# Gate/up weights of a two-layer trunk loaded in 512 KB transfers in place of 1 MB

### What is the reference?

```python
def swiglu(h, w_gate, w_up, w_down):
    return (jax.nn.silu(h @ w_gate) * (h @ w_up)) @ w_down

def moe(h, router, w_gate, w_up, w_down):           # top 2 of 8 experts
    ...
    for e in range(N_EXPERTS):
        y = y + combine[:, e:e + 1] * swiglu(t, w_gate[e], w_up[e], w_down[e])

def reference(x, ...):                              # x: 512 tokens x 1024, float32
    h = x + mla(rmsnorm(x, ...), ...)               # latent attention
    h = h + swiglu(rmsnorm(h, ...), ...)            # FFN_DIM = 2816
    h = h + swa(rmsnorm(h, ...), ...)               # windowed attention
    h = h + moe(rmsnorm(h, ...), ...)               # EXPERT_DIM = 2048
    return rmsnorm(h, final_norm)
```

### Which lines change?

Each 1 MB tile of gate/up weights is loaded by two transfers of 512 KB (two of the tile's four blocks each; 4 KB in place of 8 KB contiguous in a partition). Each half has a semaphore of its own. ScalarE waits for each half, and signals `hi_g` after each 128x1024 copy and not after two; VectorE waits and signals `lo_g` after each 128x1024 subtraction; SyncE reloads each half on its own `lo_g` count. The other counts of `lo_g` are doubled to match. ScalarE's wait for `gu_done` moves ahead of the loop.

```diff
-        raw_g = [[sem(f"raw_g{i}{j}") for j in range(2)] for i in range(2)]
+        raw_g = [[[sem(f"raw_g{i}{j}{h}") for h in range(2)] for j in range(2)] for i in range(2)]
...
             def load_g(s, par, rows):
                 for i in range(2):
-                    sp.wait_ge(lo_g, s * 2 + (i + 1))
-                    sp.dma_start(f_rg[par][i][:, :, :], rows(i)).then_inc(raw_g[par][i], 16)
+                    for half in range(2):
+                        k = slice(2 * half, 2 * half + 2)
+                        sp.wait_ge(lo_g, s * 4 + (2 * i + half + 1))
+                        sp.dma_start(f_rg[par][i][:, k, :], rows(i)[:, k, :]).then_inc(raw_g[par][i][half], 16)
...
-                    sp.wait_ge(lo_g, 2 * FFN_TOTAL + 2)
+                    sp.wait_ge(lo_g, 4 * FFN_TOTAL + 4)
...
-                    pe.wait_ge(lo_g, s * 2 + 6)
+                    pe.wait_ge(lo_g, s * 4 + 12)
...
             def hi_gu(s, par):
 
+                act.wait_ge(gu_done, s * 2 + 2)
                 for i in range(2):
-                    act.wait_ge(raw_g[par][i], s * 8 + (16 - 8 * par))
-                    act.wait_ge(gu_done, s * 2 + 2)
-                    copy(f_hg[par][:, 4 * i:4 * i + 2, :], f_rg[par][i][:, 0:2, :])
-                    copy(f_hg[par][:, 4 * i + 2:4 * i + 4, :], f_rg[par][i][:, 2:4, :]).then_inc(hi_g, 1)
+                    for half in range(2):
+                        k = 4 * i + 2 * half
+                        act.wait_ge(raw_g[par][i][half], s * 8 + (16 - 8 * par))
+                        copy(f_hg[par][:, k:k + 2, :], f_rg[par][i][:, 2 * half:2 * half + 2, :]).then_inc(hi_g, 1)
...
-                        act.wait_ge(lo_g, 2 * FFN_TOTAL + 4)
+                        act.wait_ge(lo_g, 4 * FFN_TOTAL + 8)
...
-            dve.sem_inc(lo_g, 4)
+            dve.sem_inc(lo_g, 8)
...
             def lo_gu(s, par):
                 for i in range(2):
-                    dve.wait_ge(hi_g, s * 2 + (i + 1))
                     for j in range(2):
                         k = slice(4 * i + 2 * j, 4 * i + 2 * j + 2)
-                        last = lo_part(f_lg[par][:, k, :], f_rg[par][i][:, 2 * j:2 * j + 2, :], f_hg[par][:, k, :])
-                    last.then_inc(lo_g, 1)
+                        dve.wait_ge(hi_g, s * 4 + (2 * i + j + 1))
+                        lo_part(f_lg[par][:, k, :], f_rg[par][i][:, 2 * j:2 * j + 2, :], f_hg[par][:, k, :])\
+                            .then_inc(lo_g, 1)
```

### What does the profiler show before the change?

How to read it: one execution, slowest core, us unless ns; L and a number is a source line. 1 busy time by engine, 2 the same in 40 slices (tenths; PEclk the granted TensorE clock), 3 DMA queues, 4 the chain that set the end, 5 groups by cost and what they waited for, 6 DMA issues and landing times.

```text
span 1751.2 us, 27084 instructions
## 1 busy us (share of the span) xinstructions
PE 1586.2 (91%) x10218; PEld 1262.6 (72%) x10219; DVE 1045.3 (60%) x1524; ACT 868.3 (50%) x1375; POOL 80.2 (5%) x70
## 2 busy tenths in 40 slices
PE   7999999999999999999896996969959898989991
PEld 3455448999899998654485775758849898989781
DVE  3355435444654545278435874757738787877774
ACT  2344404343444444257413655655637676766662
POOL 1000000000000000014301000000000100010000
PEclk9999999999999999978996998989979999999996
DMA  6200123545364440200014775656768898987764
GB/s 226 109 0 1 75 117 144 192 168 192 122 224 167 160 168 18 100 1 1 1 65 173 272 282 184 249 212 229 270 249 330 320 370 327 356 327 268 272 244 170
DMA packets 54952, 321.90 MB, mean 184 GB/s; under 512 B 7760, under 2 KB 8656, under 8 KB 21072
## 3 DMA queue, kind: packets, MB, share of 16 engines
q1 hardware_dynamic: 50112, 307.54, 46.9%
q0 software_dynamic: 4752, 13.11, 2.2%
HBM read 312.24 MB, written 12.58 MB: 185 GB/s over the span
## 4 chain that ended last, share of the span: by engine, by line
PE 82%; DVE 6%; issue 5%; ACT 3%; DMA 3%; ACTq 0%; SPq 0%; DVEq 0%; POOL 0%; POOLq 0%
PE PS L523 19%; PE PS L524 19%; PE PS L525 19%; PE PS L626 3%; PE PS L715 3%; PE PS L573 2%; PE PS L807 2%; PE PS L609 2%; PE PS L538 2%; PE PS L687 2%; DMA raw_gu<-in_moe_gu 2%; PE PS L660 2%; PE PS L792 1%; PE PS L793 1%; PE PS L837 1%
## 5 line engine op out<-in xcount | busy, mean ns | idle before, releaser
L523 PE MATMUL PS<-hi_gu,xT_hi 128*128 128x256 f32 x1728 | 501.0, 290 | 19.2 <-issue 19.2
L525 PE MATMUL PS<-hi_gu,xT_lo 128*128 128x256 f32 x1728 | 493.6, 286 | 0.0
L524 PE MATMUL PS<-lo_gu,xT_hi 128*128 128x256 f32 x1728 | 493.5, 286 | 0.0
L1221 DVE TENSOR_TENSOR lo_gu<-raw_gu,hi_gu 128x1024 fp32r<-128x1024 f32 x348 | 405.1, 1220 | 87.6 <-ACT hi_gu L916 86.5
L916 ACT ACTIVATE hi_gu<-raw_gu 128x1024 fp32r<-128x1024 f32 x348 | 341.9, 1051 | 31.1 <-DMA raw_gu<-in_moe_gu 26.2
L523 PEld LDWEIGHTS PS<-hi_gu,xT_hi 128*128 128x128 f32 x1728 | 336.7, 195 | 19.8 <-issue 19.7
L524 PEld LDWEIGHTS PS<-lo_gu,xT_hi 128*128 128x128 f32 x1728 | 336.8, 195 | 0.1
L525 PEld LDWEIGHTS PS<-hi_gu,xT_lo 128*128 128x128 f32 x1728 | 336.0, 194 | 0.0
L1221 DVE TENSOR_TENSOR lo_down<-raw_down,hi_down 128x1024 fp32r<-128x1024 f32 x172 | 205.2, 1219 | 102.5 <-ACT hi_down L916 102.5
L523 PE MATMUL PS<-hi_down,hT_hi 128*128 128x512 f32 x432 | 173.4, 401 | 6.4 <-DVE hT_lo L1221 6.4
L916 ACT ACTIVATE hi_down<-raw_down 128x1024 fp32r<-128x1024 f32 x172 | 175.1, 1051 | 2.9 <-DMA raw_down<-in_moe_down 2.2
(11 more groups left out here) (223 smaller groups left out, 1885.9 us busy)
## 6 DMA issues: line engine op xcount, KB each, us to landing
raw_gu<-in_moe_gu SPq DMA_DIRECT2D x130, 1024.0 KB, 6.7
raw_down<-in_moe_down SPq DMA_DIRECT2D x64, 1024.0 KB, 7.1
raw_gu<-in_ffn_gu SPq DMA_DIRECT2D x44, 1024.0 KB, 5.2
raw_down<-in_ffn_down SPq DMA_DIRECT2D x22, 1024.0 KB, 4.9
w_qkv<-in_swa_w_qkv SPq DMA_DIRECT2D x6, 1024.0 KB, 8.6
mla_wo<-in_mla_w_o SPq DMA_DIRECT2D x1, 4096.0 KB, 12.7
swa_wo<-in_swa_w_o SPq DMA_DIRECT2D x2, 2048.0 KB, 8.0
y<-expert_rows SPq DMA_DIRECT2D x4, 1024.0 KB, 9.5
```

The costliest lines, as they stand in the source:

```text
L523: pe.matmul(dst, xh, wh, start=start, stop=False)
L524: pe.matmul(dst, xh, wl, start=False, stop=False)
L525: return pe.matmul(dst, xl, wh, start=False, stop=stop)
L1221: return tt(dst, src, hi.bitcast(F32), ALU.subtract)
```

### How long did it take before?

| what | value |
|---|---|
| time, median of 3 (lowest to highest) | 1750.21 us (1749.55 to 1757.51) |
| span of the profiled execution, first to last instruction | 1751.2 us |
| mean granted TensorE clock | 0.950 |
| TensorE matmul busy | 1586.2 us (91%) |
| VectorE busy | 1045.3 us (60%) |
| ScalarE busy | 868.3 us (50%) |
| queue of SyncE's transfers | 50112 packets, 307.54 MB |
| gate/up transfers | 174 of 1 MB (130 for experts, 44 for the dense stage) |
| landing of a gate/up transfer, median | 6.7 us (experts), 5.2 us (dense) |

### Faster or slower?

The kernel now needs 2.2% more time.

The changed kernel took 1790.2 us (median of 4 runs, 1785.5 to 1792.4) against 1750.1 us, a ratio of 1.0216 with a 95% interval of 1.0192 to 1.0239: slower by 2.2%, some 40 us. The profiled executions span 1788.4 and 1751.2 us, and their difference of 37 us is what the traces can explain. In the dense stage nothing changed: between 200 and 700 us TensorE has the same waits in both kernels, 3.5 us the longest.

The account below looks back on a forecast made before the run. TensorE was taken to bound the kernel where the change acts. From 1750.2 us, 2 to 3 of at most 3.9 us were taken off and nothing added: 1748 us, range 1741 to 1757, within 0.5% at 0.70.

Parts of the forecast that it names:

- plus nothing that I can place: Whole kernel: beyond 174 more SyncE issues and 4 KB rows, no added cost was counted; the term was nothing.
- SyncE has idle time: On SyncE: the 174 more transfer issues fit in its idle time, so they add nothing.
- transfers keep pace, 4 KB rows are fast enough: Experts up to 128 tokens: TensorE busy 35.00 of 35 us; 2 KB rows ran at 405 GB/s, over the 375 needed.
- the largest wait at boundaries is not shortened: Expert boundaries: TensorE's 15.1 us wait for the product follows copies whose weights had landed, so halves do not shorten it.
- 2 to 3 us are gained: Start of few-token experts: earlier splitting shortens TensorE's 3.9 us wait for the small copy, of which 2 to 3 counted.
- The way that was named for a slower kernel: Few-token experts: last parts land 1 us later, about 32 steps lose up to 0.5 us each: 1766 us; slower 0.15.

### Why was the prediction wrong?

The forecast was 1748 us, no change; measured were 1790.2, 40 us over the kernel before. The main cause is that the change makes VectorE's program longer, and that the three jumps at its return to the head of the expert loop then wait for code: 5.3, 4.7 and 3.0 us in place of 0.34, 0.25 and 0.25. This holds TensorE up at each boundary between two experts of up to 128 tokens, 10.1 to 10.5 us at each of three, with one packet of the instruction queue in each of the three gaps looked at. Leaving a body that is never entered out of VectorE's loop brought the changed kernel from 1790.2 to 1755.8 us; adding 24 instructions that are never executed to VectorE's loop in the kernel before brought that one to 1773.1 us.

- **Step "plus nothing that I can place".** This is the step that failed. The forecast listed what the change adds as issues and shorter rows, and had no term at all for the extra waits and register operations, in time or in length. VectorE executes 15 instructions more per expert of up to 128 tokens (150, not 135) and 13 more per few-token expert. That term, put at nothing, measured 37 to 38 us for VectorE and about 15 us for SyncE, each with the other's loop long or cut. The trace of before did have a warning: TensorE's "issue" waits of about 13 us at two few-token boundaries, and of 19.2 us at the third. The first of them holds two jumps of 5.0 and 3.9 us. So TensorE's jumps were slow already; VectorE, ScalarE and SyncE had no slow jump in the expert loop, and the change tipped two of the three.
- **Step "SyncE has idle time".** Right for the issues, wrong for the code. Its path per expert of up to 128 tokens grew from 98 to 162 instructions, and its jumps became slow too. Leaving the body that is never entered out of its loop took off 11.3 us with VectorE's loop long and 15.3 us with it cut. With 1 MB transfers, dead code that made the same jumps slow cost nothing (1749.7 us).
- **Step "transfers keep pace, 4 KB rows are fast enough".** Right. In an expert of up to 128 tokens TensorE was busy for 35.00 of 35 us at 366 GB/s. So it was with both loops cut, that is with the body that is never entered left out on VectorE and SyncE.
- **Step "the largest wait at boundaries is not shortened".** Wrong for the change as a whole. With both loops cut, TensorE's wait for the product fell from 15.1 to 11.1 us. By the traces not the half transfers do that (the weights had landed, and VectorE waited for ScalarE alone) but the finer hand-over: VectorE starts after one copy of ScalarE's and not after two, 1 us earlier at each of four boundaries. No run had the hand-over without the half transfers.
- **Step "2 to 3 us are gained".** Too small. Without waits for code on VectorE, and with SyncE's loop cut, the changed kernel gains 11.7 us (1740.5 against 1752.2 us for the kernel with 1 MB transfers and the same cuts). Three waits of TensorE make it up: 4.6 us less on its first entry into the body for up to 128 tokens, 4.0 less for the product, 3.0 less for the few-token copy. The first is not owed to finer transfers: in the kernel before, with nothing but dead code added to SyncE's loop, the same wait fell from 19.2 to 15.3 us. In both, SyncE issued late, the DMA engines were 35 to 39% busy in place of 99%, and the first two of TensorE's three slow jumps there took 8.0 to 8.5 us in place of 13.7. That the transfers in flight hold the jumps up is the plain reading; no run changed that alone. So the change is worth about 7 us by itself.
- **The way that was named for a slower kernel**, later landing in the few-token experts, 16 us. The last block does land later in the changed kernel (VectorE was done with the split at 972.5 and not 971.2 us), and TensorE's wait for the few-token copy grew from 3.9 to 6.5 us. But with both loops cut it is 1.9 us with the same transfers, and with SyncE's alone cut 1.2. The longer wait comes mostly from SyncE's slow jumps, and is worth a few us, not 16.

So, each against the kernel before timed beside it: with both loops cut the changed kernel is 12.3 us faster; VectorE's longer code adds 37.8 us to that, and SyncE's 14.6 us, which gives the 40.1 us measured. (These are steps from one kernel to the next, so they have to add up. Taken in the other order they are 15.3 us for SyncE and 37.1 for VectorE, nearly the same.)

What the runs do not show is where the limit lies. The kernel before with 24 dead instructions more in VectorE's loop had slow jumps, so that loop was within 24 instructions of the limit. ScalarE's loop stayed free of slow jumps in all kernels. The Trainium skill, in "Runtime: NRT & Kernel Launch", section "Instruction fetch mechanics", says that the instruction memory of most engines (TensorE's is larger) takes 32 KiB, in two blocks of 256 instructions or 16 KiB, and that a taken branch to a block outside of them has to wait for a fetch. The trace agrees on the wait: 2.9 to 5.3 us behind each jump, with a packet of an instruction queue in each. On the size it differs: each of the three waits looked at held a single packet of 8 KB. No run here shows how many blocks are kept.

### What carries over to other kernels?

In a loop with several bodies behind branches, count instructions on every engine as a cost of its own: look at the jumps at the loop's head in the chain of waits, and at the instruction queues' packets, before and after. A change that adds waits or splits transfers can be right in its own terms and still lose to its code. If "issue" sits behind a branch, shorten or lengthen a body that is never entered and time that: it changes nothing but the code's length and position.

### What did the runs show of the hardware that was not expected?

- 24 VectorE instructions that are never executed cost 20 us (1773.1 against 1752.8 us), since three jumps at each of three expert boundaries waited for code, 2.4 to 4.3 us each.
- Slow jumps are not of one size: 2.9 to 5.3 us at the boundary shown, up to 7 us on VectorE in the kernel with SyncE's loop alone cut, and 3.3 to 7.7 us on TensorE in all kernels.
- TensorE's slow jumps were slower where transfers filled the DMA engines. At its first entry into the body for up to 128 tokens two of them took 6.1 and 7.6 us with the DMA engines 99% busy. With 1 MB transfers and dead code in SyncE's loop they took 3.3 and 4.7 us at 39%, and with 512 KB transfers and both loops cut 3.5 and 5.1 us at 35%.
- 512 KB transfers with 4 KB rows, queued one behind another and beside 1 MB transfers of the down weights, kept the pace of 1 MB ones: 366 GB/s in a stretch in which TensorE never waited, where the kernel before had 375. The Trainium skill ("DMA: Bandwidth & Descriptors", section "Measured (HBM→SBUF, 128 partitions, SWDGE, issued from GpSimd)") advises 1 MiB or more for 75% of peak. For transfers issued from SyncE with several in flight, these runs show no time lost at half of that size.
